# Two resident weight slabs fetched in halves, and the first x transfer ahead of three constants, in an eight-core decoder layer

**Profiler page.** How to read it: one execution, slowest core, us unless ns; L and a number is a source line. 1 busy time by engine, 2 the same in 40 slices (tenths; PEclk the granted TensorE clock), 3 DMA queues, 4 the chain that set the end, 5 groups by cost and what they waited for, 6 DMA issues and landing times.

```text
span 662.9 us, 11574 instructions; the slowest of 8 cores (656.6 to 662.9 us)
## 1 busy us (share of the span) xinstructions
PE 532.1 (80%) x3698; PEld 268.9 (41%) x3752; DVE 477.1 (72%) x811; ACT 310.8 (47%) x694; POOL 45.7 (7%) x86
## 2 busy tenths in 40 slices
PE   1111111789999989999999999999998999999992
PEld 1111111344544447644555544544443444444441
DVE  1000000069999978999999899999999657848886
ACT  1110101127312157743999997999959216102211
POOL 1200102001000000000000000000021000000000
PEclk9999999989999989999999999999998999999997
DMA  8999999999944793335535987367559891171523
GB/s 131 197 216 200 173 170 168 169 249 244 168 70 67 106 145 70 65 64 92 101 55 97 157 140 128 65 103 119 99 74 160 149 303 78 64 253 65 201 116 127
DMA packets 19195, 89.84 MB, mean 136 GB/s; under 512 B 2208, under 2 KB 2368, under 8 KB 12352
## 3 DMA queue, kind: packets, MB, share of 16 engines
q0 software_dynamic: 12288, 71.08, 59.0%
q1 hardware_dynamic: 6848, 18.02, 8.5%
HBM read 139.06 MB, written 8.79 MB: 223 GB/s over the span
## 4 chain that ended last, share of the span: by engine, by line
PE 59%; DMA 21%; issue 8%; ACT 6%; DVE 5%; DVEq 0%; SPq 0%; POOL 0%; ACTq 0%; POOLq 0%
PE psf L751 35%; PE psf L936 17%; DMA wb<-wada 13%; DMA wres<-wslabs 4%; DVE vT L1267 3%; DMA wb<-wslabs 2%; PE psf L802 2%; DMA oht<-onehot 2%; PE psf L868 1%; PE psf L908 1%; ACT P L1060 1%; PE psf L856 1%; ACT Pb L1070 1%; ACT L1060 1%; PE psf L880 1%
## 5 line engine op out<-in xcount | busy, mean ns | idle before, releaser
L751 PE MATMUL psf<-hT,wb 128*128 128x512 bf16 (+1 forms) x1309 | 259.3, 351 | 5.8 <-DMA wb<-wslabs 1.8
L1267 DVE SCALAR_TENSOR_TENSOR vT<-uT,cpk,vT 128x512 f32<-128x512 f32 x300 | 206.7, 748 | 3.1 <-ACT vT L1035 1.0
L751 PEld LDWEIGHTS psf<-hT,wb 128*128 128x128 bf16 x1344 | 115.0, 98 | 133.7 <-issue 7.8
L751 PE MATMUL psf<-chl,wb 128*128 128x2 bf16 x768 | 23.4, 164 | 90.5 <-DMA wb<-wada 90.5
L1172 DVE COPY mtmp<-psf 128x2 f32<-128x2 f32 x16 | 2.6, 160 | 115.2 <-PE psf L751 115.2
L971 ACT ACTIVATE hT<-xst,modT,s1T 128x544 bf16<-128x544 f32 (+1 forms) x32 | 26.3, 862 | 103.5 <-DVE s1T L1177 98.0
L936 PE MATMUL psf<-woutb,yTa 128*128 128x512 bf16 x251 | 60.5, 379 | 0.6 <-DVE sgcT L1328 0.3
L936 PE MATMUL psf<-woutb,sgcT 128*128 128x512 bf16 x251 | 60.7, 379 | 0.3
L751 PEld LDWEIGHTS psf<-chl,wb 128*128 128x128 bf16 x768 | 22.2, 101 | 94.6 <-issue 93.4
L1060 ACT ACTIVATE P<-psf,nm 128x161 f32<-128x161 f32 x128 | 48.7, 395 | 4.8 <-DVE nm L1275 4.2
L1070 ACT ACTIVATE Pb<-P,rden 128x160 bf16<-128x160 f32 x128 | 44.1, 421 | 1.1 <-PE psf L868 1.0
(11 more groups left out here) (147 smaller groups left out, 622.7 us busy)
## 6 DMA issues: line engine op xcount, KB each, us to landing
wb<-wada POOLq DMA_DIRECT2D x24, 1024.0 KB, 17.9
wb<-wslabs POOLq DMA_DIRECT2D x19, 1024.0 KB, 12.2
woutb<-wout POOLq DMA_DIRECT2D x16, 512.0 KB, 15.5
vT<-xs SPq DMA_DIRECT2D x7, 1024.0 KB, 10.8
out<-vT POOLq DMA_DIRECT2D x6, 1024.0 KB, 4.6
xst<-xb POOLq DMA_DIRECT2D x8, 608.0 KB, 31.7
xst<-xa SPq DMA_DIRECT2D x8, 544.0 KB, 35.6
wres<-wslabs POOLq DMA_DIRECT2D x2, 1024.0 KB, 26.7
```

The costliest lines, as they stand in the source:

```text
L751: ins = e.matmul(out, lhsT=l, rhs=r, start=(i == 0), stop=(i == len(pairs) - 1))
L1267: e.scalar_tensor_tensor(out=acc[:, lo:lo + n], in0=ub[:, 2 + j + lo:2 + j + lo + n], scalar=cpk[:, C_CW + r * 31 + j:C_CW + r * 31 + j + ...
```

**Starting point.**

| what | before |
|---|---|
| time, median of 3 | 663.71 us |
| profiled execution, its own time | 664.43 us |
| its span (core 6, the slowest of 656.6 to 662.9) | 662.9 us |
| PE busy | 532.1 us, 80% |
| DVE busy | 477.1 us, 72% |
| ACT busy | 310.8 us, 47% |
| POOL busy | 45.7 us, 7% |
| DMA packets, bytes | 19195, 89.84 MB, mean 136 GB/s |
| chain that ended last, by engine | PE 59%, DMA 21%, issue 8%, ACT 6%, DVE 5% |
| of it, `wb<-wada` / `wres<-wslabs` / `oht<-onehot` | 13% / 4% / 2% |

**Reference program.**

```python
h = x * (1.0 + scale) + shift                   # shift, scale, gate from silu(c) @ w_ada + b_ada
proj = h @ w_in
q, k, v, g_attn, glu_a, glu_b, g_conv = split(proj)
y_attn = banded_sink_attention(q, k, v, rel_bias, sinks) * silu(g_attn)    # window 128, 16 heads, 4 kv heads
u = causal_depthwise_conv31(glu_a * sigmoid(glu_b)) + conv_b
y_conv = (silu(layer_norm(u)) @ w_pw + b_pw) * silu(g_conv)
y = concatenate([y_attn, y_conv]) @ w_out
x = layer_norm(ALPHA * x + gate * y)            # x is 8192 x 2048
```

**Change tried.** Slabs 1 and 2 are each fetched by two transfers, one for columns 0 to 127 and one for columns 128 to 255, each with a semaphore of its own. In DRAM and on chip the two halves lie one behind the other in each partition's row. A unit that reads the first half alone waits for the first semaphore, the others wait for both. On SyncE's queue the first x transfer (`x_load(e, 0)`, 544 KB) goes out right after `ct`, ahead of `rbt`, `oht` and `cpk`; `cpk` goes from second to last of the constants.

```diff
+HALVED = (1, 2)
...
+    def wcol(w, si, kc, k):
+        return A(w, k * KC * 128 + kc * 128, [[1, 128]]) if si in HALVED else w[:, kc, k * 128:(k + 1) * 128]
...
         d_res = [sem("d_res%d" % i) for i in range(NRES)]
+        d_res2 = [sem("d_res2%d" % i) for i in range(NRES)]
...
             e.dma_start(out=ct[:, :], in_=cT_d.ap()).then_inc(d_ct, 16)
-            e.dma_start(out=cpk[:, :], in_=cp_d.ap()).then_inc(d_cpk, 16)
+            x_load(e, 0)
             e.dma_start(out=rbt[:, :], in_=rb_d.ap()).then_inc(d_rb, 16)
             e.dma_start(out=oht[:, :], in_=oh_d.ap()).then_inc(d_oh, 16)
-            for n in range(8):
+            e.dma_start(out=cpk[:, :], in_=cp_d.ap()).then_inc(d_cpk, 16)
+            for n in range(1, 8):
                 x_load(e, n)
...
             def resident_load(i):
-                e.dma_start(out=A(wres[i], 0, [[1, KC * 256]]), in_=chunk(wsl_d, WSLABS.index(SLABS[i]))).then_inc(d_res[i], 16)
+                if i not in HALVED:
+                    e.dma_start(out=A(wres[i], 0, [[1, KC * 256]]), in_=chunk(wsl_d, WSLABS.index(SLABS[i]))).then_inc(d_res[i], 16)
+                    return
+                for k, sem_ in enumerate((d_res[i], d_res2[i])):
+                    e.dma_start(out=A(wres[i], k * KC * 128, [[1, KC * 128]]),
+                                in_=bass.AP(wsl_d, WSLABS.index(SLABS[i]) * 128 * ROW + k * KC * 128, [[ROW, 128], [1, KC * 128]])
+                                ).then_inc(sem_, 16)
...
                         if slab_of[u] < NRES:
                             e.wait_ge(d_res[slab_of[u]], 16)
+                            if typ == "Gs" and slab_of[u] in HALVED:
+                                e.wait_ge(d_res2[slab_of[u]], 16)
                         else:
                             e.wait_ge(d_wb[n % NWB], 16 * (n // NWB + 1))
+                    if slab_of[u] in HALVED and (typ == "Gb" or typ == "K" and u[2] == 1):
+                        e.wait_ge(d_res2[slab_of[u]], 16)
...
+        w_ = w_in0[:, cols].reshape(KC, 128, 256).transpose(1, 0, 2)
+        if SLABS.index(WSLABS[si]) in HALVED:
+            w_ = w_.reshape(128, KC, 2, 128).transpose(0, 2, 1, 3)
+        wsl[si, :, :KC * 256] = w_.reshape(128, KC * 256)
```

More of the change, by code:

```diff
@@ L801, in _ @@
                             ab = 1 if u[0] == "Gb" else 0
-                            ins = e.matmul(psf[:, k * 512:(k + 1) * 512], lhsT=wres[u[1]][:, kc, ab * 128:(ab + 1) * 128],
+                            ins = e.matmul(psf[:, k * 512:(k + 1) * 512], lhsT=wcol(wres[u[1]], u[1], kc, ab),
                                            rhs=hT[:, kc, col(512):col(512) + 512], start=(kc == 0), stop=(kc == KC - 1),
@@ L825, in _ @@
                     elif typ == "Gs":
-                        group(psf[:, bk:bk + 32], [(w[:, kc, 0:128], hT[:, kc, col(-32):col(-32) + 32]) for kc in range(KC)])
-                        group(psf[:, bk + 32:bk + 64], [(w[:, kc, 128:256], hT[:, kc, col(-32):col(-32) + 32])
+                        group(psf[:, bk:bk + 32], [(wcol(w, slab_of[u], kc, 0), hT[:, kc, col(-32):col(-32) + 32]) for kc in range(KC)])
+                        group(psf[:, bk + 32:bk + 64], [(wcol(w, slab_of[u], kc, 1), hT[:, kc, col(-32):col(-32) + 32])
                                                         for kc in range(KC)]).then_inc(s_unit, 1)
@@ L831, in _ @@
                         ab = 0 if typ == "Ga" else 1
-                        group(psf[:, bk:bk + n], [(w[:, kc, ab * 128:(ab + 1) * 128], hT[:, kc, lo:lo + n])
+                        group(psf[:, bk:bk + n], [(wcol(w, slab_of[u], kc, ab), hT[:, kc, lo:lo + n])
                                                   for kc in range(KC)]).then_inc(s_unit, 1)
@@ L839, in _ @@
                         lo, n = (col(-HALO), HALO) if tg == 2 else (col(tg * 512), 512)
-                        group(psf[:, bk:bk + n], [(w[:, kc, ci * 128:(ci + 1) * 128], hT[:, kc, lo:lo + n])
+                        group(psf[:, bk:bk + n], [(wcol(w, slab_of[u], kc, ci), hT[:, kc, lo:lo + n])
                                                   for kc in range(KC)]).then_inc(s_unit, 1)
@@ L1492, in make_in_maps @@
     for si, cols in enumerate(_slab_cols()):
-        wsl[si, :, :KC * 256] = w_in0[:, cols].reshape(KC, 128, 256).transpose(1, 0, 2).reshape(128, KC * 256)
+        w_ = w_in0[:, cols].reshape(KC, 128, 256).transpose(1, 0, 2)
+        if SLABS.index(WSLABS[si]) in HALVED:
+            w_ = w_.reshape(128, KC, 2, 128).transpose(0, 2, 1, 3)
+        wsl[si, :, :KC * 256] = w_.reshape(128, KC * 256)
     d = np.arange(127, -1, -1)
```

**Forecast.** The prediction took transfers to bound the kernel up to about 136 us, then TensorE with VectorE just as full. About 1.5 us from the earlier second slab and 0 from the queue order gave 662.2 us, range 660.3 to 664.4.

**Effect.** The kernel needs nearly the same time, 0.36% less.

| | before | after |
|---|---|---|
| median of 9 runs each, taken side by side | 665.02 us | 662.52 us |
| ratio after / before | | 0.9964, 95% interval 0.9952 to 0.9976 |
| profiled execution, its own time | 664.43 us | 661.48 us |
| its spans, slowest and mean of eight cores | 662.9, 660.2 us | 659.9, 658.0 us |

The kernel is 0.36% faster, some 2.4 us, and the interval is clear of 1. The ratio is of the fast runs alone; each median also counts one run in the chip's slower state (693.45 us before, 722.43 us after). From the page of the profile after (core 7, the slowest): the busy times are nearly those of before, the chain has lost `wres<-wslabs`, and the products of the resident slabs have no idle time before them.

A forecast was written before the change was run, and what follows sets the result against it.

The forecast's parts named there:

- one wait that ends sooner: TensorE's 2.9 us idle for the second resident slab: starting on its first half gains up to 2.9 us on core 6.
- the slabs 6.7 us apart: Transfers up to 136.8 us: slabs land some 6.7 us apart, so the second's first half is there near 133.3 us.
- That the third slab then comes in time, as its half does: TensorE after the second resident slab: the third comes in time, as its first half does; no size given.
- That VectorE passes on only what it had waited, about 1.5 us at the end: VectorE's 1.7 us wait for the second gate: taps start only that much earlier; about 1.5 us reaches the end, 1.2 at least.
- That the one-hot table would land near 21 us behind 544 KB: SyncE's reordered queue at the start: the table, waited for until 12.8 us before, comes near 21 us.
- The conclusion drawn, that the order is worth nothing: Queue order at the start: the fourth slab can go out at 24 us with the queue still full; worth 0.
- The strongest way to a slower time, a weight queue run dry: Start of the kernel: constants come after 30 us, the weight queue runs dry some 4 us, time 666.2 us.

The follow-up runs named there:

- the first comparison: The change timed side by side with the kernel before: 662.52 us against 665.02 us, ratio 0.9964.

**Why the prediction was right, and where its steps were off.**

The forecast was 662.2 us, 1.5 us faster, from one wait that ends sooner; measured were 662.52 us beside 665.02 us for the kernel before, ratio 0.9964, some 2.4 us faster. Direction and place were right. The size was too small, and one step was wrong. That the time came within 0.3 us of the forecast is partly luck: the kernel before measured 1.3 us more than the 663.71 us from which the forecast was worked out, and the gain was larger by 0.9 us.

**The main cause: TensorE starts the second weight slab on its first half, as soon as it is free.** The profile before shows it idle for 1.5 to 3.3 us there on seven cores and 0.9 us on one, 2.1 us on the mean; after the change no core waits. The prediction put the slabs 6.7 us apart, but the two times it names, 129.7 and 136.8 us, are 7.1 us apart; nothing hangs on this, as the first half comes before TensorE asks for it either way. With the halves alone the kernel had a ratio of 0.9955 (0.9938 to 0.9971). With two transfers but a wait for both it was 1.0005 (0.9990 to 1.0020) and the idle time was back.

**That the third slab then comes in time, as its half does: so it was.** No core waited for it. With only the second slab in halves, five cores waited 0.4 to 2.5 us for the third, and the ratio was still 0.9967 (0.9953 to 0.9980). Whether the third slab's half adds anything to the gain, these two ratios don't tell.

**That VectorE passes on only what it had waited, about 1.5 us at the end: the mis-sized term.** Its wait for the second gate did vanish: the time from its first to its second GLU (the product of gated value and gate) fell by 1.38 us on the mean of the cores. Two things were left out.
- TensorE's clock. Before, the clock behind the gap was 1.2 GHz on most cores (0.58 and 0.57 granted over 133 to 141 us on core 2), and the stretch from the second slab to the burst (four units of products interleaved block by block) took 16.26 us; after, 15.02 us, and 14.61 us where the clock stayed at 2.4 GHz. The rows for this stood in the windows of the profile before (0.62 over 136.5 to 141 us on core 6).
- A later wait. From its third GLU to its last convolution tap VectorE was 1.76 us quicker on the mean. Four cores of before had a second gap near 235 us, 1.8 to 2.0 us for a streamed weight slab, with 3.4 us at 1.2 GHz in and behind it, and there VectorE waited 2.7 to 3.3 us for scores of the attention; after, two cores had it, with a wait of 1.6 us. Between the cores without it the same stretch is only 0.7 us shorter after the change (351.1 and 350.4 us), so 1.0 us or more of the 1.76 comes with this second gap. Whether the change makes it rarer is not shown: two cores of eight had it with the halves alone, with the queue order alone, and with the wait for both halves.

Together VectorE was 3.1 us quicker, not 1.5. In the profiled execution 1.0 us of that was hidden by transfers that ended later for a reason not known: with the queue order alone they did not.

How much is gap and how much clock? Eight spare products in the gap, with the slab and its wait as before, gave 0.9960 (0.9946 to 0.9974), as much as the change. TensorE began the second slab no earlier, but ran it at 2.4 GHz on all eight cores. From the first to the second GLU this gave 0.9 us (10.77 us, against 11.68 us with two transfers and a wait for both), where the halves gave 1.15 us (10.53 us): there the clock alone brings most of it, and the two gains don't add up. What counts is that TensorE delivers the second gate before VectorE ends the ten taps ahead of it; an earlier start or a full clock will each nearly do. With the halves alone VectorE capped the rest: TensorE was 4.2 us ahead at the first streamed slab, the span 2.8 us. Over the whole kernel the run with the spare products doesn't price the clock cleanly, since in it a dip in the burst, to a granted clock of 0.81, and the gap near 235 us with its 1.2 GHz were missing too, and no run closed the first gap while holding the clock down.

**That the one-hot table would land near 21 us behind 544 KB: wrong.** It was waited for until 13.3 us on one core, 12.7 us on the mean of eight, 12.4 us before. What came late was the constant put last, at 20.1 us in place of 5.5 us on the mean. The conclusion drawn, that the order is worth nothing, held: with the order alone the ratio was 1.0003 (0.9990 to 1.0016). The strongest way to a slower time, a weight queue run dry, did not come about, since the fourth slab's transfer was issued at 16.9 us and not at 24 us. Why the table passes the x transfer was not tested.

**What to carry to other kernels.**

Where an engine stands idle for a weight block of which its first unit reads only a part, store the block so that this part is contiguous and give it a semaphore of its own; splitting without waiting for less was worth nothing here (1.0005). Price such a gap with what follows it: look at the granted clock in the microseconds behind it, and at every later wait of the partner engine on this one, not only at the first. Do it on every core, since the slowest one makes the time: here the slowest cores were those with a second such gap 100 us later. And find the engine that is full beside it, here VectorE, since it caps what reaches the end.

**What the runs showed of the hardware that was not expected.**

- A gap of 2 us made a stretch at 1.2 GHz longer. In three profiled kernels with the gap (before, the queue order alone, two transfers with one wait) the stretch that met it lasted about 7 us on 19 of 24 cores (on core 2 before, from 133.6 to 140.5 us) and 3.4 us on three, and there was none on two, whose gaps were 0.9 and 0.4 us. In three with the gap closed or filled (the change, the halves alone, the spare products) it was 3.4 us on 11 of 24 cores, and 13 had none. A gap does not always bring one: near 235 us two cores had gaps of 1.5 and 1.7 us after the change, and the clock stayed at 2.4 GHz. The eight spare products took 2.96 us on core 1, mostly at the slow rate, and from the second slab to the burst all ran at the full one.
- A third level. On the chip that four of the runs shared, cores 4 to 7 showed a granted clock of 0.81 for some 15 us in the burst, with both kernels profiled there that had the gap (the queue order alone, and two transfers with one wait); cores 0 to 3 had it for some 5 us. It cost TensorE 2.7 us there (25.2 in place of 22.5 us from the burst to the first streamed slab). Two of these four cores had it with the halves alone, none with the spare products, in the one profiled execution of each. The mean granted clock of the runs that the ratios there count goes the same way: on cores 4 to 7 it was 0.983 in each of the three kernels with the gap, 0.989 with the halves alone and 0.988 with the spare products; on cores 0 to 3 it was 0.987, 0.987 and 0.985, then 0.990 and 0.991. The Trainium skill ("TensorE: Matmul & The Clock Gate", Seeing it yourself) describes a peak-current limiter that takes a whole die to 13/16, 81.2%, and holds it there while the load lasts. The level agrees, 0.81. The duration does not, as the clock was back at 1.00 after some 15 us with TensorE busy all the time, and with the halves alone it was not a whole die. Why it came is open: the profile of the kernel before, from the first comparison, has the gap and no such dip.
- A 16 KB transfer queued behind one of 544 KB on the same queue, with 8 KB between them, was waited for 0.35 us longer on the mean, while VectorE got one of 167 KB, put behind both, some 14 us later than before.
